# The top level of two halving recurrences, with half of the stationary columns

## What was changed

At level `TOP`, three products take 64 stationary columns instead of 128, and so write 64 rows of PSUM: `product` (rows 64 to 127), `spread_y` (rows 0 to 63) and `a_level` (rows 0 to 63). The moving columns stay at 64. The two operations of VectorE that read the first two products take only the 64 rows that are written. In the one for `product`, the masked multiplication becomes a copy, as at this level all of the quarter that is written is kept. Nothing changes at the lower levels, nor in the order of any engine.

```diff
                 def product(c, lev):                       # VectorE
                     wait(dve, "p", c, lev - 1)
+                    if lev == TOP:
+                        rows = slice(P // 2, P)
+                        dve.tensor_copy(Pm[rows, lev - 2, :, 0:P // 2], K.ps[rows, 5, 0:N4].rearrange(
+                            "p (h n) -> p h n", h=HEADS)).then_inc(ev["pm"], 1)
+                        return
...
                 def update_y(c, lev):                      # VectorE
...
+                    if lev == TOP:
+                        rows = slice(0, P // 2)
+                        right = Y2[rows, c % 2, :, P // 2:P]
+                        dve.tensor_tensor(right, right, K.ps[rows, 7, 0:N4].rearrange("p (h n) -> p h n", h=HEADS),
+                                          ALU.subtract).then_inc(ev["y"], 1)
+                        return
...
+                def quarter(b, rows, lhsT, rhs, side):     # TensorE
+
+                    for h in range(HEADS):
+                        out = K.ps[rows, b, h * (P // 2):(h + 1) * (P // 2)]
+                        last = pe.matmul(out, lhsT[:, h, rows], side_of(rhs[:, h, :], TOP, side)[:, 0, :], start=True, stop=True)
+                    return last
...
-                    half_columns(5, lev, LT2[:, c % 2], X2[:, c % 2], 0).then_inc(ev["p"], 1)
+                    if lev == TOP:
+                        quarter(5, slice(P // 2, P), LT2[:, c % 2], X2[:, c % 2], 0).then_inc(ev["p"], 1)
+                    else:
+                        half_columns(5, lev, LT2[:, c % 2], X2[:, c % 2], 0).then_inc(ev["p"], 1)
...
-                    half_columns(7, lev, Pm[:, lev - 2], Y2[:, c % 2], 1).then_inc(ev["dy"], 1)
+                    if lev == TOP:
+                        quarter(7, slice(0, P // 2), Pm[:, lev - 2], Y2[:, c % 2], 1).then_inc(ev["dy"], 1)
+                    else:
+                        half_columns(7, lev, Pm[:, lev - 2], Y2[:, c % 2], 1).then_inc(ev["dy"], 1)
...
-                    half_columns(lev % 2, lev, x, x, 1).then_inc(ev["alev"], 1)
+                    if lev == TOP:
+                        quarter(lev % 2, slice(0, P // 2), x, x, 1).then_inc(ev["alev"], 1)
+                    else:
+                        half_columns(lev % 2, lev, x, x, 1).then_inc(ev["alev"], 1)
```

## The computation

```python
def hgrn2_chunk(S, inp):          # recurrence "a"
    ...
    decay = jnp.exp(jnp.where(incl[None, :, :, None, None], b[:, :, None] - b[:, None, :], -jnp.inf))
    attn = jnp.einsum('bthk,bshk,btshk->bhts', q, k, decay)
    ...

def gdn_chunk(S, inp):            # recurrence "g"
    ...
    L = jnp.where(strict, beta[..., :, None] * ratio * jnp.einsum('bhtk,bhsk->bhts', k, k), 0.0)
    rhs = jnp.concatenate([beta[..., None] * v, (beta * jnp.exp(G))[..., None] * k], axis=-1)
    sol = lax.linalg.triangular_solve(jnp.eye(C, dtype=L.dtype) + L, rhs,
                                      left_side=True, lower=True, unit_diagonal=True)
    ...
```

## Baseline

| | |
|---|---|
| time, median of 3 runs (lowest to highest) | 3206.33 us (3206.12 to 3207.98) |
| the profiled execution: its time, its span | 3201.76 us, 3200.1 us |
| TensorE matmuls busy over the span | 2844.3 us, 89% |
| TensorE weight loads busy over the span | 2383.2 us, 74% |
| VectorE busy over the span | 1561.3 us, 49% |
| ScalarE, GpSimd busy over the span | 1132.2 us, 637.4 us |
| mean granted TensorE clock of the profiled execution | 0.941 |

### Its profile

One profiled execution on the slowest core, in us unless ns is written; L12 is line 12 of the kernel. 1 busy time (PEld: TensorE's weight loads), 2 busy tenths in 40 slices (PEclk: granted clock), 3 DMA queues, 4 the chain that ended last, 5 costly groups with the idle time before them and its releaser, 6 DMA issues. The chain is left out here.

```text
span 3200.1 us, 36095 instructions
## 1 busy us (share of the span) xinstructions
PE 2844.3 (89%) x14309; PEld 2383.2 (74%) x14309; DVE 1561.3 (49%) x1580; ACT 1132.2 (35%) x1294; POOL 637.4 (20%) x551
## 2 busy tenths in 40 slices
PE   6997979999989986999879979998899199999993
PEld 5885758888868764888768969996678178888882
DVE  5897142222233443000023956664331489898986
ACT  5113031111122224121123523333122177878783
POOL 1000242222200004222102225555320201010102
PEclk9998999999999997999889978998898599999996
DMA  3111192212134402332131232221321399999995
GB/s 107 46 33 27 29 387 77 79 64 74 53 131 138 148 30 75 97 98 72 53 116 55 74 108 71 65 57 60 123 81 46 133 385 416 412 416 415 412 411 229
DMA packets 252240, 472.02 MB, mean 148 GB/s; under 512 B 16081, under 2 KB 178241, under 8 KB 226769
## 3 DMA queue, kind: packets, MB, share of 16 engines
q1 hardware_dynamic: 222016, 360.75, 31.8%
q0 software_dynamic: 21328, 78.48, 6.1%
q10 hardware_dynamic: 8769, 31.10, 2.4%
HBM read 378.73 MB, written 91.56 MB: 147 GB/s over the span
## 5 line engine op out<-in xcount | busy, mean ns | idle before, releaser
L3015 DVE TENSOR_TENSOR ex_w_lo<-xT,ex_w_hi 128x2048 fp32r<-128x2048 f32 x132 | 302.2, 2290 | 60.9 <-ACT ex_w_hi L2955 56.4
L102 PE MATMUL ps<-hT_hi,ff_w_hi 128*128 128x512 f32 x704 | 276.4, 393 | 14.5 <-POOL hT_lo L218 14.5
L2955 ACT ACTIVATE ex_w_hi<-xT 128x2048 fp32r<-128x2048 f32 x132 | 252.9, 1916 | 102.1 <-PE ps L104 57.8
L104 PE MATMUL ps<-hT_hi,ff_w_lo 128*128 128x512 f32 x704 | 274.9, 390 | 0.0
L103 PE MATMUL ps<-hT_lo,ff_w_hi 128*128 128x512 f32 x704 | 274.9, 390 | 0.0
L102 PE MATMUL ps<-ex_w_hi,ex_X_hi 128*128 128x512 f32 x528 | 210.8, 399 | 7.0 <-DVE ex_X_lo L3020 7.0
L104 PE MATMUL ps<-ex_w_hi,ex_X_lo 128*128 128x512 f32 x528 | 207.7, 393 | 0.0
L103 PE MATMUL ps<-ex_w_lo,ex_X_hi 128*128 128x512 f32 x528 | 207.0, 392 | 0.0
L102 PE MATMUL ps<-hT_hi,ga_w_hi 128*128 128x512 f32 x448 | 176.6, 394 | 2.8 <-POOL hT_lo L218 2.8
L103 PE MATMUL ps<-hT_lo,ga_w_hi 128*128 128x512 f32 x448 | 176.2, 393 | 0.0
L104 PE MATMUL ps<-hT_hi,ga_w_lo 128*128 128x512 f32 x448 | 175.9, 393 | 0.0
(11 more groups left out here) (463 smaller groups left out, 6787.7 us busy)
## 6 DMA issues: line engine op xcount, KB each, us to landing
xT<-in_w_up_dram SPq DMA_DIRECT2D x66, 1024.0 KB, 9.1
ex_raw<-in_w_gate_dram SPq DMA_DIRECT2D x64, 1024.0 KB, 8.9
xT<-in_w_down_dram SPq DMA_DIRECT2D x64, 1024.0 KB, 9.5
scr_y<-ff_zero POOLq DMA_DIRECT2D x1, 24576.0 KB, 76.9
dn_w<-in_w_down_dram SPq DMA_DIRECT2D x44, 512.0 KB, 3.7
scr_y<-ex_yo POOLq DMA_DIRECT2D x33, 512.0 KB, 8.3
ga_w<-in_w_in_dram SPq DMA_DIRECT2D x28, 512.0 KB, 4.0
ff_w<-in_w_gate_dram SPq DMA_DIRECT2D x22, 512.0 KB, 3.9
```

Source lines behind the costliest of these rows:

```text
L102: pe.matmul(out, w_hi, x_hi, start=start, stop=False)
L104: return pe.matmul(out, w_lo, x_hi, start=False, stop=stop)
L2955: act.activation(w.hi[:, n % PART, :], raw[n % RAW], ACT.Copy).then_inc(rounded, 1)
L3015: dve.tensor_tensor(w.lo[:, n % PART, :], raw[n % RAW], w.hi[:, n % PART, :], ALU.subtract).then_inc(split, 1)
```

## Expected

The prediction took TensorE, paced by weight loads, to bound the recurrences, with VectorE second. Saving 10.8 us, less 3.2 for width changes and 0.8 for waits, about 7 us, gave 3199.3 us, range 3194.5 to 3206.5.

## Timing with the edit

Run time stayed within half a per cent, down by 0.31%.

| | before | after |
|---|---|---|
| time, median of 7 runs each on one chip | 3207.98 us (3206.12 to 3211.35) | 3199.32 us (3192.03 to 3200.73) |
| ratio after to before, 95% interval | | 0.9969, 0.9958 to 0.9980 |
| span of the profiled execution | 3200.1 us | 3198.2 us |
| weight loads busy over the span | 2383.2 us | 2376.6 us |
| one chunk of the recurrences, at full clock | 34.67 us | 33.83 us |

The account below looks back on a forecast made before the run.

Parts of the forecast that it names:

- The weight load sets the step of a pair: TensorE's top-level products: half the columns cut each load-and-matmul pair from 0.112 to 0.056 us, saving 10.8 us in all.
- Each change of width costs one step that can't overlap: TensorE going between 128 and 64 columns, twice each way per chunk: 0.4 us a chunk lost, 3.2 us in all.
- Waits take 0.1 us a chunk: VectorE ahead of the right side: 1.2 us of room passes nearly all the saving; waits lose 0.8 us in all.
- The copy gives little: VectorE's copy in place of the masked product: little gain, since as many elements lie along each row.
- The way to the other side: Rival: each of 32 array rearrangements drains TensorE's pipeline for 0.4 us, costing 12.8 us against 10.8 saved, ending at 3209 us.

## Review

### Why the prediction was right

The kernel before took 3207.98 us and the kernel after 3199.32 us; 3199.3 was forecast. The main cause of the gain is that TensorE paces the recurrences and is itself paced there by its weight loads: with 64 columns in place of 128, a pair of load and matmul takes 0.056 us and not 0.112. Of the 1.34 us that 24 such pairs save in a chunk, 0.84 are left, and the chunk period (from one chunk's right-side product to the next's, at full clock) falls from 34.67 to 33.83 us. That the forecast time was met to 0.1 us is luck: the seven times after the change lie between 3192.03 and 3200.73 us, the forecast started from 3206.3 us where the seven times before have a median of 3208.0, and two of its terms were off in opposite ways.

- **The weight load sets the step of a pair, and half of the columns halve it: right.** Before the change a group of eight pairs took 0.89 us with 64 moving columns, and also with 128 (the right-side product, 2099.51 to 2100.40 us). After it, eight loads of 64 columns span 0.54 us, a step of 0.057. The row that the forecast leaned on, 108 ns for a load of 16 columns, is a mean over both clock levels; at full clock such a load is recorded with 97 ns. And the 192 ns for 128 columns is what the records give, while the sum printed for it, 0.97 - 7 x 0.112, comes to 186. The Trainium skill, page "TensorE: Matmul & The Clock Gate", section "LDWEIGHTS (loading the stationary operand)", gives the load time as the number of columns over 1.2 ns, which would be 107 and 53 ns by estimate. The steps of 0.111 and 0.057 us agree with that within 7%; a single load is recorded as longer, 0.192 and 0.138 us, as the records of neighbouring loads overlap.
- **Each change of width costs one step that can't overlap, 0.4 us a chunk: right in kind, but too small, and one effect was missed.** Going from 128 columns to 64 costs 0.16 us ahead of the first product (1.05 us for the group ahead in place of 0.89) and 0.20 us ahead of `spread_y` (1.09 in place of 0.89). Going back costs 0.16 us (0.61 us for eight narrow pairs in place of 0.45). Why the first two differ was not tested. The four come to 0.68 us and not 0.4. What the forecast didn't see is that the first product and the level of `attn` behind it write different halves of the rows, and run side by side: that gives back 0.17 us, shown by writing both to the same half, where the chunk took 34.00 us and not 33.83. The net loss is 0.51 us. With the first product alone narrow, the chunk was 34.52 us, a saving of 0.15 where 0.45 would have come without stalls. The Trainium skill, page "TensorEngine Tiling (Array Packing)", section "Key Properties", says that a change of tiling mode drains TensorE, and that different tiles can load and multiply in parallel. The stops of 0.16 to 0.20 us agree with the first, though no run shows what TensorE does in them, and the 0.17 us agrees with the second.
- **Waits take 0.1 us a chunk, since VectorE is the second limit: too much, it is 0, and the room for it was reckoned too large.** TensorE's matmuls are busy for 33.49 us of a stretch of 35 us at full clock, before the change and after it. The rest is its one wait in a chunk, 1.52 us for VectorE's update of Sg, and it is the same in both. The forecast gave VectorE 1.2 us of room ahead of the right side. In the trace the 0.84 us used up all that was there: its wait of 0.75 us is gone, and it starts the right side 1.23 us behind TensorE's product in place of 1.20. That costs nothing, since TensorE's product with the right side starts only 4.90 us behind, before and after.
- **The copy gives little: right.** With all products back at 128 columns and only VectorE's copy and subtraction kept, the chunk stayed at 34.67 us and the kernel at 3209.35 against 3209.01 us, ratio 0.9995 (0.9984 to 1.0006). The copy on 64 rows takes 428 ns and the masked product on 128 took 425; the subtraction takes 400 and took 416.
- **The way to the other side, a stop of 0.4 us at each change of width: did not happen.** The 0.4 us came from no row; the stops measured 0.15 to 0.20 us.

The sum was forecast as 10.8 - 3.2 - 0.8, about 7 us. By the traces it is 8 x (1.34 - 0.68 + 0.17) = 6.6 us, where the chunk periods give 6.7, and 0.17 us more behind the last chunk. The errors of the terms nearly cancelled, by luck: 0.1 us a chunk too little for the passages between widths, 0.1 too much for waits. The medians differ by 8.7 us, and the interval of the ratio, 6.4 to 13.5 us, holds the 6.9 that these make together. What the medians show above 6.9 has no cause in the traces, and is within what runs of one kernel differ by (8.7 us from the lowest to the highest after the change).

How the gain is spread over the parts bears this out. With the first product and the level of `attn` at 64 columns and `spread_y` at 128, the chunk took 33.92 us and the kernel 3202.8 against 3209.01 us, ratio 0.9981 (0.9969 to 0.9993). With `spread_y` alone at 64 columns the chunk took 34.58 us. A third narrow product that stands by itself is worth a tenth of a microsecond, and two that stand together 0.75.

### What to carry to other kernels

Where the time from one weight load to the next is the same for 64 and for 128 moving columns, as here, fewer stationary columns save time and fewer moving ones don't. But count the passages between widths: here one in and one out cost 0.30 to 0.36 us together, two thirds or more of the 0.45 us that eight narrow pairs save, so put narrow products side by side, and let neighbours write different halves of the rows. Judge a gain of this size by a period inside the trace, at full clock, and not by one time of the kernel. Look also at what the next engine has left: here VectorE's wait ahead of the right side is used up, so a further saving in that stretch would have to be judged anew.

### What was not expected of the hardware

**Halves of the array at work together.** Two neighbouring groups of 64-column products that write rows 64 to 127 and rows 0 to 63 took 0.89 us, and 1.07 us when both wrote rows 64 to 127. In the same half the second group's loads began 0.46 us behind the first group's, eight steps of 0.057, with no overlap.

**The clock moves more than the change.** Within the stage some chunks run at a lower granted clock. Busy times by stretch after the change, the columns ending in granted clock, DMA share and GB/s:

```profile
2030.00:2065.00 35.00, 33.48 (x309) 33.06 (x309) 25.66 (x65) 12.27 (x29) 20.81 (x24) 1.00 0.28 73
2065.00:2100.00 35.00, 33.48 (x283) 33.05 (x282) 22.75 (x55) 12.19 (x29) 18.28 (x20) 0.90 0.21 60
```

In the second stretch the mean of 0.90 means that some 7 of the 35 us, (1 - 0.90) / 0.5, ran at the lower of the two levels, 1.2 GHz, and 26 matmuls fewer went through. The timeline shows it from the first matmuls behind the wait of 1.5 us for VectorE, 0.77 us in place of 0.46, to the transposes:

```profile
2087.16 0.77 PE L2110 MATMUL ps<-rc_qeb,rc_Sa 128*128 128x128 f32 x2 [1.52 <-DVE rc_Sg L1998]
...
2090.49 0.87 PEld L2131 LDWEIGHTS ps<-ident,rc_k_g 128*128 128x128 f32 x4
```

Four loads take 0.87 us there and 0.47 us in a chunk at full clock. The six chunk periods between the first and the seventh right-side product add up to 211.28 us before and 207.51 us after, only 3.8 us less, although 6 x 0.84 = 5.0 us were saved: the lower clock cost 3.3 us before (two chunks of 36.3 us) and 4.5 after (chunks of 36.74 and 35.47 us). With the first two products written to the same half of the rows no chunk ran at the lower clock: its six periods add up to 204.0 us, 3.5 less than those of the change, though each was 0.17 us longer at full clock. The same wait of 1.5 us stands in chunks at full clock too, so the wait alone does not decide when the clock falls; what does is left open.
